# Hybrid decoder layer on 8 cores: high parts of the first five token slots made by GpSimd in place of ScalarE

## What was changed

The five casts are taken out of ScalarE's program and stand in GpSimd's, after those of `xk` 0 to 3 and before `xt` 5. VectorE still makes the low parts, in the same places of its program.

```diff
-HI_BY_ACT = {("xr", 0), ("xr", 1), ("xr", 3), ("k", 0), ("k", 1), ("xk", 4), ("xk", 5)} | {("xt", c) for c in range(5)}
-LO_BY_DVE = HI_BY_ACT | {("xk", i) for i in range(4)}
+HI_BY_ACT = {("xr", 0), ("xr", 1), ("xr", 3), ("k", 0), ("k", 1), ("xk", 4), ("xk", 5)}
+LO_BY_DVE = HI_BY_ACT | {("xk", i) for i in range(4)} | {("xt", c) for c in range(5)}
...
             act.activation(kq[:, 0, :, :], kk[:, :, S - CH:], ACT.Identity).then_inc(s_kq, 1)
 
-            round_weights("xt", 0)
             for h in range(GLA_HEADS):
...
             act.activation(lev[:, :, :, :], lev[:, :, :, :], ACT.Exp, scale=-scale).then_inc(s_ex, 1)
-            round_weights("xt", 1)
-            round_weights("xt", 2)
 
             act.wait_ge(s_y, LRU_TILES)
-            round_weights("xt", 3)
             for c in range(PRE):
...
-            round_weights("xt", 4)
             act.wait_ge(s_vt, 1)
```

## The computation

```python
h = _rmsnorm(x, g_mix[l])
u = h @ w_in[l]
q, k, v, og, gk_lr, xr, xg = jnp.split(u, offsets, axis=-1)
glog = log_sigmoid(gk_lr @ w_gk[l] + b_gk[l]) / GLA_GATE_NORMALIZER
o = _gla(qh, kh, vh, gh)            # chunked gated linear attention, per-channel decay
...
hr = _rglru(xc, ...)                # depthwise conv, gates, associative scan
x = x + concat(y_gla, y_lru) @ w_mix_out[l]
...
xk, xv = jnp.split(hm @ w_xkv[l], 2, axis=-1)   # cross-attention, 256 memory tokens
x = x + att @ w_xo[l]
...
x = x + (silu(dwconv(gate)) * up) @ w_ffn_out[l]
return _rmsnorm(x, g_final)
```

## Baseline

| | |
|---|---|
| time, median of 3 | 381.61 us (381.07 to 411.39) |
| the profiled execution | 381.89 us, span of its slowest core 379.9 us |
| busy: TensorE, VectorE, ScalarE, GpSimd | 363.1, 243.5, 211.3, 90.8 us |
| chain that ended last | TensorE 68%, VectorE 18%, ScalarE 5%, DMA 4% |
| granted TensorE clock per core | 0.987 to 0.995 |

### Profiler output for the unedited kernel

One profiled execution on the slowest core, in us unless ns is written; L12 is line 12 of the kernel. 1 busy time (PEld: TensorE's weight loads), 2 busy tenths in 40 slices (PEclk: granted clock), 3 DMA queues, 4 the chain that ended last, 5 costly groups with the idle time before them and its releaser, 6 DMA issues.

```text
span 379.9 us, 6213 instructions; the slowest of 8 cores (376.1 to 379.9 us)
## 1 busy us (share of the span) xinstructions
PE 363.1 (96%) x2402; PEld 313.5 (83%) x2402; DVE 243.5 (64%) x423; ACT 211.3 (56%) x343; POOL 90.8 (24%) x73
## 2 busy tenths in 40 slices
PE   5999999997999998999989999999999999999993
PEld 4766877775778898899889899799989888889982
DVE  3991497899994999423152311434569888887584
ACT  4990758699799666503004020425458676766554
POOL 3068000004010000970007776592330000000000
PEclk9799999999999999999999999999999999999998
DMA  7991650416044617300899999907999999999301
GB/s 178 332 319 58 220 170 16 152 55 222 0 142 136 221 57 223 112 2 2 274 273 336 343 342 337 296 16 237 278 302 348 313 328 326 334 338 324 142 0 55
DMA packets 22476, 77.50 MB, mean 204 GB/s; under 512 B 2672, under 2 KB 3504, under 8 KB 22320
## 3 DMA queue, kind: packets, MB, share of 16 engines
q1 hardware_dynamic: 21296, 73.70, 59.9%
q10 hardware_dynamic: 1152, 3.41, 2.7%
HBM read 76.58 MB, written 0.52 MB: 203 GB/s over the span
## 4 chain that ended last, share of the span: by engine, by line
PE 68%; DVE 18%; ACT 5%; DMA 4%; issue 2%; POOL 1%; SPq 0%; DVEq 0%; ACTq 0%
PE ps L581 18%; PE ps L1047 8%; PE ps L667 6%; PE ps L946 6%; PE ps L1084 6%; PE ps L797 5%; PE ps L591 4%; DVE w_lo L1412 3%; PE ps L915 3%; DMA raw_gla<-wstream 2%; DVE lru_xc L1512 2%; DMA raw_own<-wstream 1%; DVE lru_ix L1535 1%; PE ps L628 1%; PE ps L1010 1%
## 5 line engine op out<-in xcount | busy, mean ns | idle before, releaser
L507 POOL TENSOR_SCALAR w_hi<-raw_own 128x1024 fp32r<-128x1024 f32 x12 | 15.8, 1318 | 110.7 <-DMA raw_own<-wstream 52.8
L1412 DVE TENSOR_TENSOR w_lo<-raw_own,w_hi 128x1024 fp32r<-128x1024 f32 x28 | 33.7, 1218 | 0.7 <-ACT w_hi L1126 0.7
L1126 ACT ACTIVATE w_hi<-raw_own 128x1024 fp32r<-128x1024 f32 x24 | 25.1, 1049 | 5.0 <-PE ps L1047 2.1
L512 POOL TENSOR_TENSOR w_lo<-raw_gla,w_hi 128x1024 fp32r<-128x1024 f32 x11 | 26.0, 2363 | 0.9
L581 PEld LDWEIGHTS ps<-ht,raw_h 128*128 128x128 f32 x208 | 24.6, 190 | 0.6
L581 PE MATMUL ps<-ht,raw_h 128*128 128x130 f32 x208 | 24.9, 274 | 0.0
L507 POOL TENSOR_SCALAR w_hi<-raw_gla 128x1024 fp32r<-128x1024 f32 x11 | 11.5, 1048 | 50.0 <-DMA raw_gla<-wstream 37.2
L591 PE MATMUL ps<-a_hi,w_hi 128*128 128x512 f32 x64 | 21.0, 409 | 0.0
L581 PEld LDWEIGHTS ps<-h_own,raw_own 128*128 128x128 f32 x160 | 18.5, 190 | 2.8 <-issue 2.8
L1318 ACT ACTIVATE ht<-x,par 128x130 f32<-128x130 f32 x16 | 6.5, 403 | 24.7 <-DVE x L1731 24.7
L591 PE MATMUL ps<-a_lo,w_hi 128*128 128x512 f32 x64 | 19.8, 391 | 0.0
(11 more groups left out here) (288 smaller groups left out, 1003.6 us busy)
## 6 DMA issues: line engine op xcount, KB each, us to landing
raw_own<-wstream SPq DMA_DIRECT2D x53, 512.0 KB, 7.5
raw_gla<-wstream SPq DMA_DIRECT2D x39, 512.0 KB, 9.2
raw_h<-wstream SPq DMA_DIRECT2D x28, 512.0 KB, 7.1
x<-xT SPq DMA_DIRECT2D x7, 512.0 KB, 10.7
raw_own<-xtok SPq DMA_DIRECT2D x7, 512.0 KB, 6.4
raw_h<-wstream ACTq DMA_DIRECT2D x4, 512.0 KB, 7.4
mem_raw<-memT SPq DMA_DIRECT2D x1, 1024.0 KB, 6.1
x<-xown SPq DMA_DIRECT2D x1, 520.0 KB, 7.3
```

Of the source, the lines that this page charges most:

```text
L507: pool.tensor_scalar(w_hi[:, i % SPLIT, :], raw(n)[:, :], 1.0, 1.0, ALU.mult, ALU.mult).then_inc(s_hi["pool"], 1)
L512: pool.tensor_tensor(w_lo[:, SPLIT_AT[n] % SPLIT, :], raw(n)[:, :], w_hi[:, SPLIT_AT[n] % SPLIT, :].bitcast(F32), ALU.subtract).then_inc(s ...
L1126: act.activation(w_hi[:, i % SPLIT, :], raw(n)[:, :], ACT.Identity).then_inc(s_hi["act"], 1)
L1412: dve.tensor_tensor(w_lo[:, i % SPLIT, :], raw(n)[:, :], w_hi[:, i % SPLIT, :].bitcast(F32), ALU.subtract).then_inc(s_lo["dve"], 1)
```

## Forecast, written ahead of the run

VectorE was taken to set the pace where the change acts. Gain 0 from ScalarE and two holds of 0.6 to 1.0 us, less a few hidden tenths, gave +1.2 us: predicted 382.8 us, range 381.0 to 384.6 us.

## Measured

Run time stayed within half a per cent, up by 0.29%.

| | before | after |
|---|---|---|
| time, median of 12 | 381.74 us | 382.76 us |
| ratio, 95% interval | | 1.0029 (1.0018 to 1.0039) |
| the profiled execution: its span on the slowest core | 379.9 us | 381.1 us |
| mean span of its 8 cores | 378.2 us | 379.8 us |
| busy VectorE, ScalarE, GpSimd | 243.5, 211.3, 90.8 us | 244.5, 206.7, 97.2 us |

The kernel became 0.3% slower, 1.0 us between the medians, by the interval 0.7 to 1.5 us. ScalarE lost 4.6 us of work and GpSimd got 6.4 us of busy time for five casts of 1.05 us, 5.25 us: already the busy time says that the casts waited.

The account below looks back on a forecast made before the run.

Parts of the forecast that it names:

- The five casts of 1.05 us taken from ScalarE, 5.25 us, shorten nothing: ScalarE is off VectorE's chain from 127.41 to 151.18 us: relief gains 0, at best a few tenths.
- The two engines shut each other out, for as long as one cast: A GpSimd cast getting in between two VectorE operations holds the next up by up to 1.05 us; expected twice.
- Which slots collide: Slot 0 before the scans (127.41 us), slot 3 near the product at 146.64 us: 0.6 to 1.0 us each.
- Slots 1, 2 and 4 cost about 0.1 us: Second and third casts, beside a reciprocal and PSUM evacuations, cost about 0.1 us; fifth, beside PSUM reads, nothing.
- Two holds less "a few tenths where the delay hides" make +1.2 us, all of it passed on to the end: On VectorE's chain: two holds of 0.6 to 1.0 us, less hidden tenths, lengthen chain and end by 1.2 us.

## Afterwards

### Why the prediction was right, and where one of its steps missed

The main cause of the measured +1.0 us (ratio 1.0029, 1.0018 to 1.0039): two of the five casts on GpSimd get in ahead of operations of VectorE that did not run beside them, and VectorE is the critical engine there. They lengthen its critical stretch, from the operation with which VectorE takes up the last recurrence after a wait of 5.6 us to the start of the decayed keys' low parts, from 27.21 to 28.77 us. Two additional, useless casts of the same two slots by GpSimd, with all five real ones left on ScalarE, gave the same 28.76 to 28.79 us and +1.37 us in the mean span of the cores; three casts moved alone, those of slots 1, 2 and 4, gave -0.02 us; and with all five on GpSimd but three of them timed to fall beside operations that do not exclude them, the stretch was 27.26 or 27.27 us in seven cores of eight and the mean core span 0.59 us under that of the kernel before (of which the theory explains nothing).

- *The five casts of 1.05 us taken from ScalarE, 5.25 us, shorten nothing.* Right. ScalarE's busy time fell by 4.6 us, and with three of the five moved, none of which got in VectorE's way in seven cores of eight, the mean core span changed by -0.02 us (standard error 0.22). ScalarE now begins the high parts of the decayed keys at 145.79 us without a wait for its own casts, and VectorE comes to their low parts only at 149.38 us.
- *The two engines shut each other out, for as long as one cast.* Right, and the sizes of the two holds too: 0.6 to 1.0 us was given for each, and the stretch grew by 0.71 us with slot 0 moved alone and by 0.85 us with slot 3 moved alone. The Trainium skill, GPSIMD Engine Reference, section 1 Specifications, says that GpSimd shares its SBUF interfaces with VectorE, with contention for VectorE instructions that have two SBUF inputs or run in a 2-port mode. By that rule, the trace agrees: an operation with one input in PSUM (1.20 us for the evacuation of a key block, with slot 0's cast timed to run beside it) was not held, and low parts, with two inputs in SBUF, were (3.20 us for two in place of 2.35).
- *Which slots collide.* Right for slots 0 and 3. The cast of slot 0 was placed ahead of the scans of the decay, and there it was; what it held was a copy of two elements, 0.88 us in place of 0.16. That of slot 3 was placed at a product some 2 us later than where it fell, the low parts of slots 1 and 2; the hold was within the size given all the same. Why slot 3 collides in every core: its ring place is freed when TensorE ends the block of cross-attention key 4, and TensorE starts that block only once VectorE has evacuated key 0 (TensorE waits 0.8 us for it in the profile after). So the cast comes 24.80 to 24.82 us after the start of VectorE's stretch in all eight cores. In seven it held the low parts; in the eighth, where VectorE was 0.35 us behind, the product of queries and keys (1.26 us in place of 0.42). The cast of slot 0 comes 6.48 to 6.54 us after the start in all eight; what ties it to VectorE is not isolated.
- *Slots 1, 2 and 4 cost about 0.1 us.* Near: nothing in seven cores and 0.35 us in the eighth, for slot 2, which is 0.04 us in the mean. But that slot 1 is harmless is chance. When the casts of slots 0 and 3 were timed to later moments, that of slot 1 got in among the level subtractions in three of six cores and cost 0.85 us in each.
- *Two holds less "a few tenths where the delay hides" make +1.2 us, all of it passed on to the end.* This step was off, and the near agreement of the total (+1.2 us given, +1.0 us measured) is in part luck. The deduction had no ground: the two holds measured 0.71 + 0.85 = 1.56 us, and none of it was hidden up to the first product of the mixer's output, 40.7 us behind the stretch in every core before and after. The mean span of the eight profiled cores grew by 1.6 us (379.8 against 378.2 us, with 0.4 us of it before the first cast). Over its twelve executions the changed kernel's cores took 379.4 us in the mean, the kernel before 378.0 and 377.9 us in two later series, so about 1.4 us less. The slowest core's time, which is what was predicted, grew by only 0.7 to 1.5 us. From the mixer's first product to the end the cores took 189.9 to 192.0 us before and 189.9 to 191.0 us after; the means, 190.8 and 190.4 us, differ by less than the cores do, so that anything came back there is not shown. Why the slowest core lost less than the mean stays open.

### What to carry to other kernels

Before work goes to GpSimd because it is idle, ask what VectorE does at that very moment: when it got in ahead of operations with two SBUF inputs on the critical path a cast of 1.05 us cost 0.85 us here, beside an evacuation of PSUM nothing. When its semaphore fires decides whether it can collide: where the request hangs on a step of VectorE, as that of slot 3 did, it comes at the same distance in every core (24.80 to 24.82 us), and one more wait on a chosen step of VectorE can move the cast into a harmless place (three such waits brought the stretch from 28.77 to 27.26 us). Moving one request can free another to collide, so all of them have to be looked at again. And a hold costs only what the path waits for it: in one core 3.55 us of holds on products behind that stretch made the way to the mixer's first product only 0.17 us longer. An idle engine relieved of work (5.25 us of ScalarE here) is worth what the path waits for it, here nothing.

### What the runs showed of the hardware that was not expected

A copy of two elements from SBUF to SBUF was held until the cast ended (0.88 us in place of 0.16), though it has one input, while a reciprocal from SBUF to SBUF with one input ran beside a cast at its usual 1.74 us. The Trainium skill, "DVE: opcode table, instruction layouts, handler registers and perf-mode slots", section 7 Perf-mode slots, says that operations with one source can use the mode with two ports at fp32 too; that would fit the copy, and no run here varied it.

Which engine goes first in a run of short operations is not settled by the order of asking. Against the same seven level subtractions of VectorE (two SBUF inputs, some 0.35 us each), a cast asked for 1.2 us into the run waited until it was over (2.15 us for 1.05), although VectorE's later operations started behind the request. With slots 1, 2 and 4 alone on GpSimd, casts asked for 0.41 to 0.44 us into the run waited likewise in four cores; with slots 0 and 3 timed to later moments, casts asked for 0.38 to 0.47 us into it got in between two subtractions in three cores and held the run up by 0.85 us. What decides between the two is not shown.
